# A two-block transformer kernel: where the final norm of the first block stands, and how the second block's modulation rows are spread over a feed-forward stage

## What was changed

The final norm of the first block (`dve_norm(... "fin" ...)`, eight multiplications) is moved from behind the second block's normalization to the end of `dve_ffn2`, ahead of it. So the second block starts from the normalized x: `b1a` no longer holds `g_fin`, and the product of the two scales (`both`) falls away. The load of the constants `C2`, which take the place of buffers of F2, waits for the end of that norm.

The 24 row tiles were spread one to a tile of F2 over 24 tiles from 4 to 32, each load issued one tile ahead (`i + 1`). Now they are spread over 14 tiles from 5 to 24, one or two to a tile, and each load is issued at its own tile (`i`).

```diff
@@ dve_mv_second
         amp(e, w, "b1a", vec("g_n1"), m2(1), b1a)
         amp(e, w, "b2a", vec("g_n2"), m2(4), b2a)
-        w.wait_ge(*setup.at("b1a"))
-        e.tensor_tensor(b1a, b1a, vec("g_fin"), ALU.mult).then_inc(*setup.of("b1f"))
@@ sp_ffn
-            for c in F.more.get("rows2", {}).get(i + 1, ()):
+            for c in F.more.get("rows2", {}).get(i, ()):
                 load(e, w, (MV[c][0], MV[c][1], 2048), (mvV, c, 1, 0))
@@
-    TILES2 = [i for i in range(4, 33) if i not in (8, 17, 18, 26, 27)]
-    ROWS2 = {i: (MV_1 + n,) for n, i in enumerate(TILES2)}
-    assert MV_1 + len(TILES2) == len(MV)
+    PER2 = {5: 2, 6: 1, 9: 2, 10: 2, 11: 2, 12: 2, 14: 2, 15: 1, 19: 1, 20: 2, 21: 2, 22: 2, 23: 2, 24: 1}
+    ROWS2, c = {}, MV_1
+    for i, n in PER2.items():
+        ROWS2[i] = range(c, c + n)
+        c += n
+    assert c == len(MV)
@@ dve_ffn2
         e.tensor_tensor(f2_tmp[5], f2_tmp[5], f2_tmp[4], ALU.mult).then_inc(*finV.of("sum2"))
+        dve_norm(e, w, "fin", xv, KT, vec("g_fin"), f2_tmp[4], xv, nfV)
@@ sp_b2
-        w.wait_ge(*finV.at("sum2"))
+        w.wait_ge(*endN[0].at(*endN[1:]))
         e.dma_start(C2, dr["cst2"][:, 0:NCSTA]).then_inc(*c2L.of("c2"))
@@ dve_b2
-        w.wait_ge(*setup.at("b1f"))
-        w.wait_ge(*statA.at("b2", "exp"))
-        e.tensor_tensor(f2_tmp[5], f2_tmp[5], f2_tmp[4], ALU.mult).then_inc(*finV.of("both"))
-        w.wait_ge(*finV.at("both"))
+        w.wait_ge(*endN[0].at(*endN[1:]))
         dve_norm3(e, w, b2_parts, bn)
-        dve_norm(e, w, "fin", xv, KT, vec("g_fin"), f2_tmp[4], xv, nfV)
```

## The computation

```python
def first_block(...):
    ...
    x = x + gate * swiglu(modulate(rms(x, ffn2_norm), ...), ffn2_w_in, ffn2_w_out)
    return rms(x, final_norm)                      # g_fin

def second_block(x, c, ...):
    mod = silu(c) @ w_ada[0] + b_ada[0]            # 1024 x 6144
    sh1, sc1, gt1, sh2, sc2, gt2 = split(mod, 6)
    h = rmsnorm(x, norm1_g) * (1.0 + sc1) + sh1
    z = h @ w_in                                   # q, k, v, ... of the attention
    ...
    x = x + gt1 * (mix @ w_o)
```

## The kernel as it stood

| what | value |
|---|---|
| time, median of 3 runs | 2686.59 us (2685.81 to 2690.36) |
| profiled execution: time, span | 2686.59 us, 2684.7 us |
| busy, share of the span | TensorE 95%, VectorE 65%, ScalarE 40%, GpSimd 19% |
| chain of work that ended last | TensorE 80%, VectorE 10%, ScalarE 5% |
| TensorE's waits for a low part of a weight, 1565 to 2000 us | 7.4 us in 5 waits: 1.0, 1.3, 1.3, 1.3, 2.6 |
| TensorE's wait for the second block's first input | 6.7 us |
| granted clock in 1947.0 to 1954.6, 1954.6 to 1958.0, 1958 to 1962 us | 0.74, 0.57, 1.00 |
| DMA in 1954.6 to 1958.0 us | 426 GB/s |

### One profiled run, no edit

How to read it: one execution, slowest core, us unless ns; L and a number is a source line. 1 busy time by engine, 2 the same in 40 slices (tenths; PEclk the granted TensorE clock), 3 DMA queues, 4 the chain that set the end, 5 groups by cost and what they waited for, 6 DMA issues and landing times.

```text
span 2684.7 us, 33399 instructions
## 1 busy us (share of the span) xinstructions
PE 2559.6 (95%) x13354; PEld 2155.2 (80%) x13354; DVE 1744.4 (65%) x2781; ACT 1081.1 (40%) x1678; POOL 504.1 (19%) x476
## 2 busy tenths in 40 slices
PE   7999999989999989989999999999989789999998
PEld 4999999979889978966888778888868565788886
DVE  4998898878888876167622467567663654543444
ACT  5432233356566553044422333222442345443343
POOL 0100010025765741000000011000010441021110
PEclk8999999999999989989999999999999989999999
DMA  7224334323111121020322235545424412322221
GB/s 277 80 102 141 126 141 166 130 110 116 68 71 68 36 110 63 17 94 1 110 94 94 90 116 193 202 166 213 186 96 142 112 46 94 110 94 92 104 88 45
DMA packets 59562, 295.66 MB, mean 110 GB/s; under 512 B 14864, under 2 KB 20112, under 8 KB 31376
## 3 DMA queue, kind: packets, MB, share of 16 engines
q1 hardware_dynamic: 58256, 283.57, 29.4%
q10 hardware_dynamic: 1152, 9.96, 1.0%
HBM read 271.75 MB, written 20.71 MB: 109 GB/s over the span
## 4 chain that ended last, share of the span: by engine, by line
PE 80%; DVE 10%; ACT 5%; POOL 2%; issue 2%; DMA 1%; SPq 0%; DVEq 0%; POOLq 0%; ACTq 0%
PE ps L314 79%; POOL rp L3532 1%; POOL x L1968 1%; POOL x L1967 1%; DMA x<-in_x 0%; DVE wl L966 0%; PE ps L3688 0%; DVE wl L982 0%; DVE gr L2590 0%; DVE w L916 0%; DVE nb L2576 0%; ACT L712 0%; POOL h L1667 0%; DVE ol L1336 0%; DVE q L724 0%
## 5 line engine op out<-in xcount | busy, mean ns | idle before, releaser
L314 PE MATMUL ps<-xs,wh 128*128 128x512 f32 x1408 | 439.9, 394 | 11.4 <-DVE xs L1016 7.8
L314 PEld LDWEIGHTS ps<-xs,wh 128*128 128x128 f32 x1408 | 267.1, 190 | 70.2 <-issue 10.2
L314 PE MATMUL ps<-xs,wl 128*128 128x512 f32 x704 | 276.6, 393 | 0.0
L966 DVE TENSOR_TENSOR wl<-w,wh 128x2048 fp32r<-128x2048 f32 (+2 forms) x76 | 167.6, 2208 | 134.1 <-ACT wh L960 133.9
L314 PE MATMUL ps<-x1h,wl 128*128 128x512 f32 x584 | 231.6, 396 | 0.0
L314 PE MATMUL ps<-x1h,wh 128*128 128x512 f32 x528 | 213.6, 405 | 7.9 <-DVE x1lr L1820 5.7
L314 PE MATMUL ps<-h,wh 128*128 128x512 f32 x704 | 217.0, 389 | 1.3 <-DVE wl L966 1.3
L314 PE MATMUL ps<-x1lr,wh 128*128 128x512 f32 x528 | 208.4, 395 | 0.0
L960 ACT ACTIVATE wh<-w 128x2048 fp32r<-128x2048 f32 (+2 forms) x76 | 140.4, 1849 | 165.6 <-PE ps L314 140.9
L982 DVE TENSOR_TENSOR wl<-w,wh 128x2048 fp32r<-128x2048 f32 x46 | 109.9, 2389 | 97.6 <-ACT wh L973 97.6
L314 PEld LDWEIGHTS ps<-xs,wl 128*128 128x128 f32 x704 | 133.7, 190 | 28.2
(11 more groups left out here) (579 smaller groups left out, 6159.8 us busy)
## 6 DMA issues: line engine op xcount, KB each, us to landing
w<-in_adat SPq DMA_DIRECT2D x52, 1024.0 KB, 4.8
w<-in_f1i SPq DMA_DIRECT2D x22, 1024.0 KB, 4.8
w<-in_f2i SPq DMA_DIRECT2D x22, 1024.0 KB, 5.5
w<-in_f3i SPq DMA_DIRECT2D x22, 1024.0 KB, 4.8
w<-in_f1o SPq DMA_DIRECT2D x20, 512.0 KB, 3.4
s_tables<-t ACTq DMA_DIRECT2D x4, 2368.0 KB, 8.1
w<-in_ada SPq DMA_DIRECT2D x8, 1024.0 KB, 9.0
w<-in_whf SPq DMA_DIRECT2D x8, 1024.0 KB, 4.8
```

The lines of the kernel that those rows point to most:

```text
L314: return e.matmul(out, l, r, start=st, stop=sp)
L966: e.tensor_tensor(lo[:, 0:key[2]], ap, hi[:, 0:key[2]].bitcast(F32), ALU.subtract).then_inc(*loV.of(key))
```

## Timing with the edit

Change in run time: +0.58%.

The changed kernel takes 2702.53 us (median of 4 runs, 2701.29 to 2704.83), beside 2686.2 us for the kernel before: 16.3 us more between the medians. The ratio over all runs is 1.0058, 95% interval 1.0047 to 1.0070, which is 15.6 us (12.6 to 18.8). The profiled execution has a span of 2701.1 us, against 2684.7.

The account below looks back on a forecast made before the run. TensorE was taken to set the pace in the second feed-forward stage and at its end, so only its waits count: 2686.6 + 3.2 (seam) + 4.5 (late row tiles) = 2694.3 us. Predicted 2694 us, between 2689.3 and 2700; slower 61%.

Parts of the forecast that it names:

- The seam, +3.2 us forecast: End of second feed-forward stage: final norm's multiplications delay TensorE's next input 5.4 us, less 1.5 and 0.7 us, +3.2 us.
- the constants would still come in time: At the seam: the constants are loaded 5 us later, still ahead of the first rotation.
- The further tenths for the low clock: Behind the seam: TensorE's longer idle time may keep the low clock for some further tenths of a us.
- Which tiles would be late: Feed-forward stage: the run of four double tiles, 20 to 23, holds TensorE; 9 to 12 should just fit.
- A loop from the split of a weight: Double tiles: landings after 5.3 and 2.5 us, one row tile, next split; about 12 us against 9.5 or 10.9.
- the size of the stage's loss, 4.5 us forecast: Feed-forward stage: double row tiles at weight tiles 20 to 23 make TensorE wait, together +4.5 us.
- three or four waits of 1.3 to 1.5 us: Weight tiles 20 to 23: TensorE held 1.3 to 1.5 us three or four times, together +4.5 us.
- the slack that was to take up the rest: Feed-forward stage: slack absorbs one double tile whose loop of about 12 us exceeds its weight tile; no size given.
- The waits behind the table steps: Feed-forward stage: three TensorE waits of 1.3 us stay, since those tiles keep one row tile.

## Afterwards

### Why the prediction was wrong

The direction was right and the size was not: 2694 us with an upper bound of 2700 was forecast, 2702.5 came, a loss of 15.6 us (16.3 between the medians) in place of 7.7.

**The main cause.** Most of the loss is in the feed-forward stage, which grew from 387.9 to 399.7 us. Pairs of 1 MB row tiles, asked for only at the weight tile that uses them, land late; VectorE, in whose program the row tiles stand ahead of the next split, waits for them (20.2 us in 8 waits, where it had none before) and then splits the next weight late; TensorE waits for that weight. With only the row tiles changed the kernel took 11.3 us more than the one before by the ratio of all runs (interval 7.5 to 15.0; 9.5 between the medians), and its stage was 399.8 us long. The largest single piece is a collision at weight tile 23: a 2.4 MB store of tables, issued by ScalarE 0.3 us after the second of two row loads, shared the DMA engines, full at up to 434 GB/s, with them, and the second row tile landed after 13.7 us. Issuing this one store five weight tiles earlier let that row tile land after 7.0 us and took 7.9 us off the time (2695.2 against 2703.1 us).

**The seam, +3.2 us forecast: right in the trace.** The multiplications of the final norm, 5.4 us, less the 1.5 us in which VectorE had waited and the 0.7 us product, lengthened the seam from 7.54 to 10.63 us, +3.1, with and without the other part of the change. With the norm alone moved, the time was 2688.58 against 2688.36 us (-1.3 to +3.5 us), so the times themselves do not resolve it. That the constants would still come in time held: the rotation began 0.1 us behind the first projections, as before. The further tenths for the low clock were put down to TensorE's longer idle time at the seam, and that did not hold. The first 74 matmuls behind the seam took 1.0 us more in the changed kernel and 0.8 us more with the row tiles alone, where the wait was the old 6.7 us; they took nothing more with the norm alone moved, where it was 9.8 us. Why the clock stays low longer with the new row tiles is open.

**Which tiles would be late: right in kind.** A loop from the split of a weight, over the landing of two row tiles and their multiplications, to the next split was put at 12 us against weight tiles of 9.5 and 10.9 us, with nothing lost at tiles 9 to 12. The first turn measured 11.9 us, tiles 9 to 12 fit, and with the store moved away the turn of tile 23 was 12.0 us.

**The step that failed: the size of the stage's loss, 4.5 us forecast, 11.8 measured.** It was summed as three or four waits of 1.3 to 1.5 us, for four weight tiles with two row tiles each. These waits did not follow from the loop either: 12 us is 2.5 us over a weight tile of 9.5 us and 1.1 us over one of 10.9, and the slack that was to take up the rest was not sized. They were 0.2, 1.9 and 5.9 us, and two things were left out of the sum:

- The store. The sum took every pair of row tiles to land as the median load of the kernel before did, 5.3 us and 2.5 us later, and looked only at the queue of the weight and row loads. ScalarE's store at the last step of each table was in the code, and the trace of the kernel before had it at 1835.79 us, in weight tile 23. At tile 23 it came 0.3 us behind the second row load, when the run of double tiles had no slack left. The same store is also issued at the double tiles 5 and 14, but there long after the row loads (11.7 us at 14), and VectorE did not wait for those row tiles. The Trainium skill, "DMA: Bandwidth & Descriptors", section "Issuing engines are not separate DMA queues", says that transfers started by different engines run on the same 16 DMA engines and interleave; the trace agrees, with 13.7 us for the second row tile beside the store and 7.0 us for the same one with the store moved away.
- The clock. A wait was counted by its own length. Behind the waits of 1.9 and 5.9 us the granted clock was 0.50, and the next weight tiles took 12.8 and 14.0 us for work of 10.9 us: 5.0 us on top of 8.0 us of waits.

With the store moved away the stage was 4.8 us longer than before, close to the 4.5 forecast, but that is partly luck. It was made of 2.2 us of waits for row tiles, 1.9 us of low clock and 0.5 us at the third table step, where the forecast had waits alone.

**The waits behind the table steps.** All three of 1.3 us were taken to stay. Two did; the third was covered, because the slow tile 24 gave VectorE time. With the store moved away it came back as 1.8 us: VectorE now closes the row sums there too, 0.5 us ahead of the split.

**What late loading explains, and what not.** With the loads one weight tile earlier and the same two row tiles a weight tile, 7.0 of the stage's 11.8 us came back, no wait for a row tile was left, and the time was 7.8 us over the kernel before. So two row tiles are not too much work for VectorE as such. The other 4.8 us stayed in another form: the waits behind two table steps grew from 1.3 to 2.2 us, and the clock fell behind each. A small load for the table step now stood behind the row tiles in SyncE's order, and VectorE waited 1.4 and 0.5 us for it; the closing of the row sums added 0.5 us to the second. Neither was tried apart. The last 1.3 us of the difference of the two spans, behind 1998 us, goes with the row tiles (1.0 us with them alone, 0.1 us with the norm alone) and was not traced to a cause.

### What to carry to other kernels

Work in bundles asks for its loads in bundles: before two loads are put where one was, count the loop from the freed slot over the landing to the next freed slot, and hold it against the shortest tile of the run, with the slack at its start. List every transfer of every engine in that stretch, stores too; one store of 2.4 MB at the wrong tile cost more here than the whole move of a norm onto the critical path. A wait of the engine that sets the pace has to be priced with the slow clock behind it.

### What the runs showed of the hardware

- A TensorE wait of 1.3 us left the granted clock at 1.00; behind waits of 1.8 to 2.2 us it fell in most cases (0.50 behind 1.9 us, 0.67 over 4 us behind 2.2 us) and not in all (behind 1.8 us at the third table step, with the store issued earlier, it stayed at 1.00). The low stretch behind a wait of 1.9 us cost 1.9 us, as much as the wait; behind 5.9 us it cost 3.1 us.
- A longer wait did not always mean a longer low stretch. Behind a wait of 9.8 us, with the norm alone moved, 74 matmuls took 19.20 us; behind a wait of 6.7 us, with the row tiles alone changed, the same 74 took 19.98 us.
- Of two 1 MB loads issued 0.4 us apart, with a 2.4 MB store 0.3 us behind the second on another engine's queue, the first landed after 6.0 us and the second after 13.7 us. With the store issued five weight tiles earlier they landed after 4.9 and 7.0 us. So a store issued behind a load still held it up by 6.7 us.
- Three different repairs (loads earlier, no row tiles at 23, store earlier) each left the stage at 392.74 us in the profile, with different waits inside it.
